# One instruction of 2048 columns in place of two of 1024 for splitting a weight unit in a decoder trunk

## What was changed

From unit 12 on (counting from 0) both engines handle a unit in one instruction of 2048 columns, which fills two neighbouring slots. The counters go up by two with it. ScalarE waits once, for the whole unit two back to be used, where it waited for each half of it; VectorE waits for the whole high part. The first twelve units, TensorE's program and the loads are as they were.

```diff
@@ scalar @@
             def split(q, j):
 
                 act.wait_ge(raw_landed[j % 4], 16 * (q + j // 4 + 1))
-                for h in range(2):
-                    if not (isinstance(q, int) and 8 * q + 2 * j + h < 4):
-                        act.wait_ge(sub_used, 8 * q + 2 * j + h - 3)
-                    A(w_hi[:, (2 * j + h) % 4, :, :],
-                      raw[:, j % 4, h * 1024:(h + 1) * 1024].rearrange("p (k n) -> p k n", k=2),
-                      ACT.Copy).then_inc(hi_ready, 1)
+                if isinstance(q, int) and 8 * q + 2 * j < 2 * 12:
+                    for h in range(2):
+                        if not 8 * q + 2 * j + h < 4:
+                            act.wait_ge(sub_used, 8 * q + 2 * j + h - 3)
+                        A(w_hi[:, (2 * j + h) % 4, :, :],
+                          raw[:, j % 4, h * 1024:(h + 1) * 1024].rearrange("p (k n) -> p k n", k=2),
+                          ACT.Copy).then_inc(hi_ready, 1)
+                else:
+                    act.wait_ge(sub_used, 8 * q + 2 * j - 2)
+                    s = 2 * (j % 2)
+                    A(w_hi[:, s:s + 2, :, :].rearrange("p s k n -> p (s k n)"), raw[:, j % 4, :],
+                      ACT.Copy).then_inc(hi_ready, 2)
@@ vector @@
             def split(q, j, halves=(0, 1)):
 
+                if not (isinstance(q, int) and 8 * q + 2 * j < 2 * 12):
+                    dve.wait_ge(hi_ready, 8 * q + 2 * j + 2)
+                    dve.wait_ge(sub_used, 8 * q + 2 * j - 2)
+                    s = 2 * (j % 2)
+                    V.tensor_tensor(w_lo[:, s:s + 2, :, :].rearrange("p s k n -> p (s k n)"), raw[:, j % 4, :],
+                                    w_hi[:, s:s + 2, :, :].rearrange("p s k n -> p (s k n)").bitcast(F32),
+                                    ALU.subtract).then_inc(lo_ready, 2)
+                    return
                 for h in halves:
                     dve.wait_ge(hi_ready, 8 * q + 2 * j + h + 1)
```

## The program it belongs to

```python
for l in range(DEPTH):
    mod = cond @ w_mod[l] + b_mod[l]
    sh1, sc1, g1, sh2, sc2, g2 = jnp.split(mod, N_MOD, axis=-1)
    h = modulate(rms_norm(x, norm_gain[l, 0]), sh1, sc1)
    ...
    if l % 2 == 0:
        y = attention_mixer(h, w_attn_in[i], b_forget[i], w_attn_out[i])
    else:
        y = pool_mixer(h, w_pool[i], pool_scale[i])
    x = x + g1[:, None, :] * y
    h = modulate(rms_norm(x, norm_gain[l, 1]), sh2, sc2)
    x = x + g2[:, None, :] * conv_ffn(h, w_up[l], conv_w[l], conv_b[l], w_down[l])
return rms_norm(x, final_gain)

def conv_ffn(h, w_up, conv_w, conv_b, w_down):
    u = h @ w_up
    ...
    for i in range(CONV_WIDTH):
        y = y + up[:, i:i + S] * conv_w[i]
    a, g = jnp.split(y, 2, axis=-1)
    return (jax.nn.silu(g) * a) @ w_down
```

## Where the time went without the edit

| | |
|---|---|
| executions | 2188.79, 2190.8, 2280.12 us (median 2190.8) |
| profiled execution, span from first to last instruction | 2187.8 us (no other time of it is recorded) |
| mean granted clock of TensorE | 0.979 |
| busy: TensorE, VectorE, ScalarE | 2084.2, 1641.8, 1046.5 us |
| share of the span in the chain of waits: TensorE, VectorE, DMA, ScalarE | 83%, 7%, 4%, 2% |
| high halves (ScalarE), 1024 columns each | 664 of 1056 ns mean, 693.2 us |
| low halves (VectorE), 1024 columns each | 664 of 1224 ns mean, 800.9 us |
| busy time of VectorE of 260.00 us from 300.00 (attention) | 227.62 us |
| busy time of VectorE of 200.00 us from 1700.00 (last MLP) | 121.50 us |

### Profiler output for the unedited kernel

How to read it: one execution, slowest core, us unless ns; L and a number is a source line. 1 busy time by engine, 2 the same in 40 slices (tenths; PEclk the granted TensorE clock), 3 DMA queues, 4 the chain that set the end, 5 groups by cost and what they waited for, 6 DMA issues and landing times.

```text
span 2187.8 us, 44195 instructions
## 1 busy us (share of the span) xinstructions
PE 2084.2 (95%) x16452; PEld 2048.2 (94%) x16452; DVE 1641.8 (75%) x2297; ACT 1046.5 (48%) x1309; POOL 306.6 (14%) x459
## 2 busy tenths in 40 slices
PE   3789999999899999999999998899999999999997
PEld 3779998998899999999999997899999999999997
DVE  5987897898887887878978886778854565555655
ACT  3337564453556544455445444455543454434542
POOL 3332222224211121111211110011000000000000
PEclk9789999999999999999999999999999999999999
DMA  9988998988676898777997774377755555555551
GB/s 322 364 313 280 363 325 311 342 315 289 249 264 236 290 378 294 279 272 254 357 333 261 265 282 128 115 279 265 251 177 188 177 188 175 190 176 190 176 189 58
DMA packets 235521, 555.71 MB, mean 254 GB/s; under 512 B 13992, under 2 KB 15000, under 8 KB 235160
## 3 DMA queue, kind: packets, MB, share of 16 engines
q1 hardware_dynamic: 180120, 352.93, 47.1%
q0 software_dynamic: 55296, 201.35, 25.2%
HBM read 552.14 MB, written 2.10 MB: 253 GB/s over the span
## 4 chain that ended last, share of the span: by engine, by line
PE 83%; DVE 7%; DMA 4%; issue 3%; ACT 2%; DVEq 0%; POOL 0%; POOLq 0%; ACTq 0%
PE ps L500 26%; PE ps L501 26%; PE ps L502 26%; DMA mraw<-in_w_mod 4%; DVE macc L1107 2%; DVE w_lo L1093 2%; PE ps L543 1%; PE ps L555 1%; PE ps L525 1%; PE ps L526 1%; ACT w_hi L828 1%; PE ps L527 1%; ACT work L828 0%; DMA work<-in_w_mod 0%; ACT macc L828 0%
## 5 line engine op out<-in xcount | busy, mean ns | idle before, releaser
L1093 DVE TENSOR_TENSOR w_lo<-raw,w_hi 128x1024 fp32r<-128x1024 f32 x664 | 800.9, 1224 | 423.7 <-ACT w_hi L828 421.8
L828 ACT ACTIVATE w_hi<-raw 128x1024 fp32r<-128x1024 f32 x664 | 693.2, 1056 | 848.2 <-PE ps L502 807.4
L500 PE MATMUL ps<-h_hi,w_hi 128*128 128x256 f32 x3328 | 952.9, 286 | 33.3 <-DVE w_lo L1093 21.1
L501 PE MATMUL ps<-h_lo,w_hi 128*128 128x256 f32 x3328 | 948.8, 285 | 0.0
L502 PE MATMUL ps<-h_hi,w_lo 128*128 128x256 f32 x3328 | 948.5, 285 | 0.0
L500 PEld LDWEIGHTS ps<-h_hi,w_hi 128*128 128x128 f32 x3328 | 646.2, 194 | 34.9 <-issue 34.7
L501 PEld LDWEIGHTS ps<-h_lo,w_hi 128*128 128x128 f32 x3328 | 646.1, 194 | 0.0
L502 PEld LDWEIGHTS ps<-h_hi,w_lo 128*128 128x128 f32 x3328 | 646.1, 194 | 0.0
L500 PE MATMUL ps<-g_hi,w_hi 128*128 128x256 f32 x1664 | 475.0, 285 | 3.6 <-DVE w_lo L1093 3.4
L502 PE MATMUL ps<-g_hi,w_lo 128*128 128x256 f32 x1664 | 471.5, 283 | 0.0
L501 PE MATMUL ps<-g_lo,w_hi 128*128 128x256 f32 x1664 | 471.5, 283 | 0.0
(11 more groups left out here) (132 smaller groups left out, 1043.6 us busy)
## 6 DMA issues: line engine op xcount, KB each, us to landing
mraw<-in_w_mod POOLq DMA_DIRECT2D x366, 512.0 KB, 6.1
raw<-in_w_up SPq DMA_DIRECT2D x176, 1024.0 KB, 5.1
raw<-in_w_down SPq DMA_DIRECT2D x88, 1024.0 KB, 5.1
raw<-in_w_attn_in SPq DMA_DIRECT2D x48, 1024.0 KB, 7.7
raw<-in_w_attn_out SPq DMA_DIRECT2D x16, 1024.0 KB, 7.7
work<-in_w_mod POOLq DMA_DIRECT2D x18, 512.0 KB, 8.2
raw<-in_w_pool SPq DMA_DIRECT2D x4, 1024.0 KB, 5.3
work<-in_x SPq DMA_DIRECT2D x1, 2048.0 KB, 13.0
```

The costliest lines, as they stand in the source:

```text
L500: mm(o, wh, ah, start=st, stop=False, skip_group_check=True)
L501: mm(o, wh, al, start=False, stop=False, skip_group_check=True)
L828: return nc.scalar.activation(o, i, f, **kw)
L1093: V.tensor_tensor(w_lo[:, s, :, :], raw[:, j % 4, h * 1024:(h + 1) * 1024].rearrange("p (k n) -> p k n", k=2), w_hi[:, s, :, :].bitcast(F3 ...
```

## Measured

New time over old: 1.0437, so slower.

The changed kernel takes 2285.81 us (median; 2283.08 to 2289.06) against 2190.36 us, a ratio of 1.0437 with a 95% interval of 1.0421 to 1.0452. The execution of 2280.12 us of the kernel before stands 4% above its other three; it counts in the median of 2190.36 us and is left out of the ratio. The profiled span went from 2187.8 to 2281.4 us.

What follows compares the result with a forecast made beforehand. TensorE was taken to set the pace, with joining adding latency: 39 us of stalls after gate groups, 5 at block ends, 3 for squares and 10 in attention sum to 57 us. It predicted 2248 us, range 2218 to 2285.

Steps and rivals of the forecast that it cites:

- TensorE bounds, and the saved busy time of the other engines is worth nothing: Where the change acts, TensorE sets the pace; the busy time saved, about 0.1 us a unit, is off its path.
- Duration of the joined instructions: For a unit of 2048 columns, a joined copy on ScalarE takes 1.95 us and a joined subtraction on VectorE 2.35 us.
- The chain after a gate group: Taps start at 4.2 us, ScalarE is free at 9.5, subtraction ends at 13.8; TensorE needs it at 11.4, stalling 2.4 us.
- 22 such stalls, 39 us: After gate groups, 7 stalls of 2.4 us and 15 of 1.5 us behind a modulation sum, 39 us together.
- 8 for the ends of the first layer's blocks and for the squares: First-layer block ends, where ScalarE also has a modulation product, add 5 us; the squares add 3 us.
- A stall costs its own length: Each TensorE stall after a gate group was counted at its length only, 7 x 2.4 + 15 x 1.5 = 39 us.
- 10 us for the attention stretch: In the attention stretch, where VectorE has little room, the joined instructions add an estimated 10 us.
- The way to the other side: Iterations absorb most of the stall and attention gains from shorter instructions, giving 2205 us; chance of within 2% 0.34.

## Review

### Why the prediction was wrong in size

The main cause of the 95 us is the two units split around each of the 22 gate groups of the MLPs (a gate group is eight units of the up projection, ended by SiLU and the gate product). The joined unit before the convolution taps makes the taps start 2 us later. The joined unit after the gate product, the late unit, then hands nothing on until 2048 columns are through both engines. TensorE stands still 57.3 us in 24 waits, 22 of them for the late unit and two short ones near the starts of the MLPs, and behind ten of them its clock is at half for a few microseconds, which makes the same matmuls of the MLPs 23.7 us longer. With halves put back for the two units around each gate group, and all others joined, the kernel took 2208.59 us instead of 2285.81; the kernel before takes 2190.36.

- **TensorE bounds, and the saved busy time of the other engines is worth nothing: right.** ScalarE was busy 56.8 and VectorE 32.1 us less, and the end came later. With halves only around the gate groups, VectorE was busy 13.7 us less in the second MLP than in the kernel before, and the MLP took the same 769.7 us.
- **Duration of the joined instructions (1.95 and 2.35 us forecast): right**, 1.92 and 2.29 us.
- **The chain after a gate group (taps at 4.2 us, ScalarE free at 9.5, subtraction done at 13.8, stall 2.4 us, and 1.5 us with a modulation sum before): right.** The trace has 4.2, 9.5 and 13.9, and stalls of 2.5 to 2.6 us in most of the second MLP's later groups, 1.7 us with the modulation sum.
- **22 such stalls, 39 us, with 8 for the ends of the first layer's blocks and for the squares: too small.** The MLPs' waits came to 57.3 us where the sum had 47. The plain stalls were 2.5 us instead of 2.4 and those with a modulation sum before 1.7 instead of 1.5, which makes 43 us where 39 was forecast. The three block ends of the first layer, where ScalarE has a modulation product before the late unit, added 4.3 us where 5 were forecast; the squares added well under 1 us where 3 were; the two waits near the starts of the MLPs, 1.7 us, had no term. The largest part that was missing, 8 us, comes from ScalarE's table loads. The rows that the sum was read from lie late in the MLP. In the first block of each MLP, which is entered just after a square root, ScalarE loads its table twice in every iteration, once before the SiLUs and once before the first copy of the next iteration, which is the late unit's:

```profile
670.64 1.28 ACT L828 ACT_TABLE_LOAD   x1
...
676.49 1.28 ACT L828 ACT_TABLE_LOAD   x1
677.78 1.91 ACT L828 ACTIVATE w_hi<-raw 128x2048 fp32r<-128x2048 f32 x1
```

  TensorE's stall behind these, and one behind a gate group of a later block, with a modulation sum before it as well:

```profile
682.23 0.58 PE L500 MATMUL ps<-h_hi,w_hi 128*128 128x256 f32 x1 [3.04 <-DVE w_lo L1097]
...
1031.47 0.39 PE L500 MATMUL ps<-h_hi,w_hi 128*128 128x256 f32 x1 [1.65 <-DVE w_lo L1097]
```

  The kernel before has these loads too, inside its slack. Here they lie in the late unit's chain after three of the four gate groups of such a block (after the fourth the block is left), and the stall there is 3.0 us instead of 1.7: 6 x 1.4, about 8 us. The Trainium skill, "ScalarE: Activation LUTs", section "What ACT_TABLE_LOAD costs", gives a load some 1283 ns; the trace agrees, with 1.28 us. The section adds a drain of some 1380 ns for every switch to another set; the trace differs there: the copy starts 1.29 us after the load does, and the stall grows by 1.4 us in all.
- **A stall costs its own length: the step that failed.** The sum had no term for TensorE's clock. Ten of the 24 pauses in the MLPs had a stretch at half clock at their end or just behind it, as one of 2.57 us had, whose matmuls went from 0.12 to 0.21 us apart; the MLPs' mean granted clock fell from 1.00 to 0.98, and their matmuls took 23.7 us longer. With TensorE given idle matmuls in place of the pauses, the clock was back at 1.00 and the kernel 18.3 us faster than the changed one. That TensorE's clock is gated to half after a spell of idleness is also what the Trainium skill says, "TensorE: Matmul & The Clock Gate", section "Part 1: The HAM clock gate"; the trace agrees in that the half clock came with pauses, of 2.5 to 3.3 us here, though six others of that length had none.
- **10 us for the attention stretch: right in size, by luck.** The first MLP began 11.1 us later. With the joined subtraction alone it began 2.2 us later, with the coarse wait alone 6.9 us, with the joined copy alone 14.6 us, so the cost there goes with ScalarE's part of the change rather than with VectorE's full load, on which the term was put. In which step was not taken apart. The same program up to that point, in three traces (the changed kernel, the one with halves around the gate groups, the one with added matmuls), began the first MLP at 565.5 to 569.2 us, so one trace each doesn't separate a few microseconds.
- **The way to the other side (the iterations absorb most of the stall and the attention stretch gains, 2205 us): it didn't happen.** The stalls came in full, and the attention stretch lost 11.1 us.

The sum by what was measured in the traces: TensorE idle 56.1 us more in the MLPs (57.3 us of waits, less the small ones that were there before); busy 23.7 us more; 11.1 and 2.7 us outside them: 93.6 us, the difference of the two spans.

### What to carry to other kernels

Joining two instructions of a chain of engines nearly doubles the time to the first hand-over at every link, so before joining look for the place where the chain has the least slack, and work it through there in microseconds; the mean busy shares don't show it. Leave the pieces small at such places and join elsewhere: with only the two units around each gate group split, the second MLP took its old 769.7 us. The Trainium skill, "Perfetto Trace Analysis", section "Optimizing Scalar/DVE Operations", says the same of engines that aren't saturated but cause bubbles on others, namely that breaking instructions up may let work complete sooner; the runs here agree, by 77 us. When TensorE is the bound, price a new stall at more than its length where its clock drops behind it: here 57 us of stalls brought 24 us more of matmuls at half clock. And read a loop's rows from more than one of its blocks.

### What the runs showed of the hardware that was not expected

In the changed kernel's MLPs, pauses of TensorE of 2.5 to 3.3 us came with stretches of some 3 us and more at a granted clock near 0.5 (1.2 GHz), ten times of sixteen, with matmuls of 256 columns 0.21 us apart instead of 0.12. With only the copy joined the pauses were shorter, and five of 1.9 to 2.3 us came with such a stretch too. Matmuls whose result nobody reads, put into the pauses, made the kernel faster than the pauses did: 431 more matmuls, 18.3 us less time. Joining itself saves little: two copies of 1024 columns back to back take 2.00 us and one of 2048 1.92 us; two subtractions 2.36 us and one 2.29 us.
